# Routed experts: rounding of heavy and first units in two parts, counts in bf16, an early root, and half of the sort among the first expert matmuls

### What does this kernel compute?

```python
def _moe_sublayer(x, ffn_norm_g, w_router_group, ...):
    ht = _rms(x, ffn_norm_g).reshape(B * S, D)                       # 256 x 2048
    g_prob = jax.nn.softmax(ht @ w_router_group + b_router_group)
    p_group, g_sel = lax.top_k(g_prob, 1)                            # one of 4 groups for each token
    e_logit = (ht @ w_router_expert + b_router_expert).reshape(T, 4, 4)[jnp.arange(T), g_sel[:, 0]]
    top_val, top_idx = lax.top_k(e_logit, 2)                         # two of its 4 experts
    w_top = jax.nn.softmax(top_val) * p_group
    combine = ...                                                    # 256 x 16, two weights in a row
    for e in range(16):                                              # D_EXPERT = 256
        hid = jax.nn.silu(ht @ w_expert_gate[e]) * (ht @ w_expert_up[e])
        y = y + combine[:, e:e + 1] * (hid @ w_expert_down[e])
    return x + y

def rglru_block(u, w_in, conv_w, conv_b, ...):
    proj = u @ w_in                                                  # the "a_in" units
    xr = causal_depthwise_conv(proj[..., D_RNN:], conv_w, conv_b)
    ...
```

### What does the change do?

The heavy units (every fourth, of expert and down units) and the first four expert units are rounded in two halves on ScalarE and on VectorE; TensorE waits for the first half at the start of the unit and for the second half in the middle. The first four expert units are also loaded in two halves, each after the read of its own group number instead of all four. The count takes its one-hot and its constants in bf16; the group's one-hot is written a second time in float32, and the clear of `vals` is gone. A root of one element is computed on ScalarE ahead of the last `take_tokens`. Sort steps 4 to 7 stand in the middle of expert units 0 to 3, and their rounding behind the rounding of units 2 to 5. In the recurrent layer, `take_xr(0)` moves from step 1 to step 2, behind the remainder of unit 4.

```diff
-        earlier, w = at("earlier", [P, P], w)
+        earlier, w = at("earlier", [P, P], w, BF16)
+        ones16, w = at("ones16", [P, P], w, BF16)
+        group16, w = at("group16", [P, 2, 4], w, BF16)
...
+        def halved(u):
+            return u < 4 or u % 4 == 0 and u < 96
+
+        def half_of(u):
+            return u if u < 4 else 3 + u // 4
...
-            at_rank = [sp.value_load(gid[0:1, r:r + 1], min_val=0, max_val=NGRP - 1) for r in range(4)]
+            at_rank = []
             for u in range(64):
                 k, j, q = U0["experts"] + u, u // 16, u % 16
+                if u < 4:
+                    at_rank.append(sp.value_load(gid[0:1, u:u + 1], min_val=0, max_val=NGRP - 1))
                 sp.wait_ge(unit_done, k - SLOTS + 1)
+                if u < 4:
+                    for half, landed in ((0, raw_half[u]), (1, raw_in[k % SLOTS])):
+                        sp.dma_start(raw[:, k % SLOTS, 1024 * half:1024 * half + 1024].rearrange("p (kt n) -> p kt n", n=256),
+                                     vg[0, :, ds(at_rank[u] * EPG, 1), 4 * half:4 * half + 4, :]
+                                     .rearrange("p e kt n -> p (e kt) n")).then_inc(landed, 16)
+                    continue
                 sp.dma_start(raw[:, k % SLOTS, :].rearrange("p (kt n) -> p kt n", n=256),
                              (vg if q < 8 else vu)[q // 4 % 2, :, ds(at_rank[q % 4] * EPG + j, 1), :, :]
                              .rearrange("p e kt n -> p (e kt) n")).then_inc(raw_in[k % SLOTS], 16)
...
-                o, g0, g1 = psx[:, 0, :], r4[:, 0, 0, :], r4[:, 0, 1, :]
-                pe.matmul(o[:, 0:4], ones[:, :], g0, start=True, stop=False)
-                pe.matmul(o[:, 0:4], ones[:, :], g1, start=False, stop=True)
+                o, g0, g1 = psx[:, 0, :], group16[:, 0, :], group16[:, 1, :]
+                pe.matmul(o[:, 0:4], ones16[:, :], g0, start=True, stop=False)
+                pe.matmul(o[:, 0:4], ones16[:, :], g1, start=False, stop=True)
                 pe.matmul(o[:, 4:8], earlier[:, :], g0, start=True, stop=True)
-                pe.matmul(o[:, 8:12], ones[:, :], g0, start=True, stop=False)
+                pe.matmul(o[:, 8:12], ones16[:, :], g0, start=True, stop=False)
                 pe.matmul(o[:, 8:12], earlier[:, :], g1, start=False, stop=True).then_inc(count_mm, 1)
...
-            for t in range(8):
+            for t in range(4):
                 sort(t)
...
+                if halved(u):
+                    pe.wait_ge(lo_half, half_of(u) + 1)
+                else:
+                    pe.wait_ge(lo_ready, k + 1)
                 if q < 4 and j:
                     pe.wait_ge(hidz_done, 5 * (j - 1) + RANKS[r][-1][1] + 1)
...
+                    if kk == 4 and halved(u):
+                        pe.wait_ge(lo_ready, k + 1)
...
                     if kk == 3:
-                        if u == 5:
+                        if u < 4:
+                            sort(4 + u)
+                        elif u == 5:
                             turn_onehot()
...
-                pe.wait_ge(lo_ready, k + 1)
+                if r:
+                    pe.wait_ge(lo_ready, k + 1)
+                else:
+                    pe.wait_ge(lo_half, half_of(64 + u) + 1)
...
                 for f in range(2):
+                    if f and r == 0:
+                        pe.wait_ge(lo_ready, k + 1)
...
+            act.activation(sq[:, 1, 0, 0:1], ones[:, 0:1], ACT.Sqrt)
             take_tokens(7)
...
-            for t in range(4):
-                sorted_hi(t)
-            hi_c(U0["experts"])
-            sorted_hi(4), sorted_hi(5)
-            hi_c(U0["experts"] + 1)
-            sorted_hi(6), sorted_hi(7)
+            def hi_routed(u):
+                k = U0["experts"] + u
+                if not halved(u):
+                    hi_c(k)
+                else:
+                    if u < 4:
+                        act.wait_ge(raw_half[u], 16)
+                    else:
+                        act.wait_ge(raw_in[k % SLOTS], k // SLOTS * 16 + 16)
+                    act.activation(high[:, k % SLOTS, 0:UW // 2], raw[:, k % SLOTS, 0:UW // 2], ACT.Copy).then_inc(hi_half, 1)
+                    if u < 4:
+                        act.wait_ge(raw_in[k % SLOTS], k // SLOTS * 16 + 16)
+                    act.activation(high[:, k % SLOTS, UW // 2:UW], raw[:, k % SLOTS, UW // 2:UW], ACT.Copy).then_inc(hi_ready, 1)
+
+            sorted_hi(0), sorted_hi(1)
+            hi_routed(0)
+            sorted_hi(2), sorted_hi(3)
+            hi_routed(1)
...
-                hi_c(U0["experts"] + u + 2)
+                hi_routed(u + 2)
+                if u < 4:
+                    sorted_hi(4 + u)
...
-                hi_c(U0["down"] + u + 2)
+                hi_routed(64 + u + 2)
...
             link(dve.tensor_scalar(earlier[:, :], causal16, 0.0, None, ALU.is_lt))
+            dve.memset(ones16[:, :], 1.0)
...
-                tt(one_hot, key, over4(top), ALU.is_equal)
+                if done is None:
+                    tt(one_hot, key, over4(top), ALU.is_equal)
+                else:
+                    dve.tensor_tensor(one_hot, key, over4(top), ALU.is_equal).then_inc(done, 1)
...
             group, e4 = r4[:, 0, :, :], r4[:, 1, :, :]
-            first_best(group, r4[:, 2, :, :], rl[:, :, 0:4], r1[:, 0, :], r1[:, 1, :])
+            first_best(group16[:, :, :], r4[:, 2, :, :], rl[:, :, 0:4], r1[:, 0, :], r1[:, 1, :], grouped)
+            tt(group, r4[:, 2, :, :], over4(r1[:, 1, :]), ALU.is_equal)
             dve.tensor_tensor(e4, rl[:, :, 0:4], over4(r1[:, 0, :]), ALU.subtract).then_inc(comb_z, 1)
-            dve.wait_ge(comb_z, 1)
-            dve.memset(vals[:, :, :], 0.0).then_inc(grouped, 1)
...
-            for t in range(4):
-                sorted_low(t)
-            lo_c(U0["experts"])
-            sorted_low(4), sorted_low(5)
-            lo_c(U0["experts"] + 1)
-            sorted_low(6), sorted_low(7)
+            def lo_routed(u):
+                k = U0["experts"] + u
+                if not halved(u):
+                    lo_c(k)
+                    return
+                for half, c, ready, done in ((0, half_of(u), hi_half, lo_half), (1, k, hi_ready, lo_ready)):
+                    w = slice(UW // 2 * half, UW // 2 * half + UW // 2)
+                    dve.wait_ge(ready, c + 1)
+                    dve.tensor_tensor(low[:, k % SLOTS, w], raw[:, k % SLOTS, w], high[:, k % SLOTS, w].bitcast(F32),
+                                      ALU.subtract).then_inc(done, 1)
+
+            sorted_low(0), sorted_low(1)
+            lo_routed(0)
+            sorted_low(2), sorted_low(3)
+            lo_routed(1)
...
-                lo_c(U0["experts"] + u + 2)
+                lo_routed(u + 2)
+                if u < 4:
+                    sorted_low(4 + u)
...
-                lo_c(U0["down"] + u + 2)
+                lo_routed(64 + u + 2)
...
-                if u < 20 and u % 2:
+                if u == 2:
+                    take_xr(0)
+                elif 2 < u < 20 and u % 2:
                     take_xr(u // 2)
-                elif u < 40 and u % 2:
+                elif 20 <= u < 40 and u % 2:
                     take_gate((u - 21) // 2)
```

More of the change, by code:

```diff
@@ L308, in mixer_moe_rnn_attention @@
         hi_ready, lo_ready = sem("hi_ready"), sem("lo_ready")
+        hi_half, lo_half = sem("hi_half"), sem("lo_half")
+        raw_half = [sem(f"raw_half{k}") for k in range(4)]
         unit_done = sem("unit_done")
@@ L1984, in _, with first_best @@
             peak = lambda o, x: link(dve.tensor_reduce(o, x, AX.X, ALU.max))
-            def first_best(one_hot, key, x, best, top):
+            def first_best(one_hot, key, x, best, top, done=None):
                 peak(best, x)
```

### Where does the old version spend its time?

How to read it: one execution, slowest core, us unless ns; L and a number is a source line. 1 busy time by engine, 2 the same in 40 slices (tenths; PEclk the granted TensorE clock), 3 DMA queues, 4 the chain that set the end, 5 groups by cost and what they waited for, 6 DMA issues and landing times.

```text
span 3428.7 us, 59580 instructions
## 1 busy us (share of the span) xinstructions
PE 3295.0 (96%) x25854; PEld 3198.0 (93%) x25854; DVE 1888.0 (55%) x1680; ACT 1490.3 (43%) x1522; POOL 182.6 (5%) x162
## 2 busy tenths in 40 slices
PE   7999999899998999999999999999999999999998
PEld 7898788898878999999999999999988999999998
DVE  6654545566667655554444544555676544545454
ACT  4334444455554674443333434433454433434342
POOL 1140000000011220100000000100000000000001
PEclk8999999999999999999999999999999999999999
DMA  5544344488775445555555555555434666665664
GB/s 183 187 140 127 121 123 138 141 262 272 257 271 171 142 138 177 172 178 172 176 179 172 174 178 175 173 171 170 151 123 136 184 186 188 190 185 184 187 188 139
DMA packets 554399, 598.50 MB, mean 175 GB/s; under 512 B 11728, under 2 KB 533200, under 8 KB 554224
## 3 DMA queue, kind: packets, MB, share of 16 engines
q1 hardware_dynamic: 550176, 588.42, 54.7%
q0 software_dynamic: 1552, 5.92, 0.6%
q10 hardware_dynamic: 2496, 1.56, 0.2%
HBM read 593.76 MB, written 2.10 MB: 174 GB/s over the span
## 4 chain that ended last, share of the span: by engine, by line
PE 80%; DVE 8%; ACT 5%; DMA 4%; issue 2%; SPq 0%; POOL 0%; ACTq 0%; DVEq 0%; POOLq 0%
PE acc L530 22%; PE acc L534 22%; PE acc L532 22%; DVE low L1671 3%; ACT high L1165 3%; PE psx L1012 1%; DMA raw<-in_w_expert_up 1%; DMA raw<-in_w_expert_gate 1%; PE acc L921 1%; DMA raw<-in_w_expert_down 1%; PE acc L923 1%; PE acc L922 1%; ACT probs L1278 1%; PE psx L750 1%; PE psx L996 1%
## 5 line engine op out<-in xcount | busy, mean ns | idle before, releaser
L530 PE MATMUL acc<-gh,high 128*128 128x256 f32 (+1 forms) x4416 | 916.9, 289 | 33.9 <-DVE low L1671 30.1
L1671 DVE TENSOR_TENSOR low<-raw,high 128x2048 fp32r<-128x2048 f32 x290 | 672.1, 2321 | 481.5 <-ACT high L1165 480.6
L534 PE MATMUL acc<-gh,low 128*128 128x256 f32 (+1 forms) x4416 | 899.1, 285 | 0.0
L532 PE MATMUL acc<-gl,high 128*128 128x256 f32 (+1 forms) x4416 | 899.0, 285 | 0.0
L1927 DVE TENSOR_TENSOR low<-raw,high 128x2048 fp32r<-128x2048 f32 x264 | 605.3, 2293 | 408.0 <-ACT high L1344 408.0
L1165 ACT ACTIVATE high<-raw 128x2048 fp32r<-128x2048 f32 x290 | 554.2, 1914 | 423.1 <-DMA raw<-in_a_w_in 66.0
L530 PEld LDWEIGHTS acc<-gh,high 128*128 128x128 f32 x4416 | 692.5, 190 | 43.8 <-issue 23.7
L1344 ACT ACTIVATE high<-raw 128x2048 fp32r<-128x2048 f32 x264 | 505.3, 1914 | 519.3 <-DMA raw<-in_mlp_w 511.4
L532 PEld LDWEIGHTS acc<-gl,high 128*128 128x128 f32 x4416 | 692.6, 190 | 0.0
L534 PEld LDWEIGHTS acc<-gh,low 128*128 128x128 f32 x4416 | 687.4, 189 | 0.0
L530 PE MATMUL acc<-fh,high 128*128 128x272 f32 (+1 forms) x2048 | 414.2, 283 | 0.0
(11 more groups left out here) (422 smaller groups left out, 3434.4 us busy)
## 6 DMA issues: line engine op xcount, KB each, us to landing
raw<-in_mlp_w SPq DMA_DIRECT2D x256, 1024.0 KB, 5.6
raw<-in_w_in SPq DMA_DIRECT2D x60, 1024.0 KB, 5.2
raw<-in_a_w_in SPq DMA_DIRECT2D x40, 1024.0 KB, 5.2
raw<-in_w_expert_gate SPq DMA_DIRECT2D x32, 1024.0 KB, 6.6
raw<-in_w_expert_up SPq DMA_DIRECT2D x32, 1024.0 KB, 6.3
raw<-in_w_expert_down SPq DMA_DIRECT2D x32, 1024.0 KB, 5.1
raw<-in_w_kv SPq DMA_DIRECT2D x32, 1024.0 KB, 5.5
raw<-in_a_w_out SPq DMA_DIRECT2D x20, 1024.0 KB, 5.0
```

The source lines that it names most:

```text
L530: pe.matmul(o[n], hw[:, k, c[n]], h, start=first, stop=False)
L532: pe.matmul(o[n], hw[:, k, c[n]], l, start=False, stop=False)
L534: m = pe.matmul(o[n], lw[:, k, c[n]], h, start=False, stop=last)
L1671: dve.tensor_tensor(low[:, slot, :], raw[:, slot, :], high[:, slot, :].bitcast(F32), ALU.subtract)\
```

### How long did it take before?

| what | value |
|---|---|
| time, median of 3 runs | 3429.84 us (3424.12 to 3432.81) |
| the profiled execution's own time | 3430.53 us |
| its span in the profile | 3428.7 us |
| busy: TensorE, VectorE, ScalarE | 96%, 55%, 43% of the span |
| mean granted TensorE clock | 0.985 |
| DMA, mean over the span | 175 GB/s |
| 751 to 815 us (expert units): TensorE busy, DMA share, rate | 58.34 of 64 us, 0.82, 263 GB/s |
| 911 to 973 us (down units): TensorE busy, DMA share, rate | 57.77 of 62 us, 0.77, 271 GB/s |
| 641 to 664 us (head of the routed layer): TensorE busy, granted clock | 13.28 of 23 us, 0.78 |
| TensorE waits for `low` at the down matmuls (L965) | 4.2 us in 4 (acc), 3.0 us in 3 (psx) |

### What did the forecast say?

The prediction took TensorE in the expert and down stages to be bounded by a loop through one buffer slot. Its terms, 22 + 3 + 2 = 27 us, gave 3403 us, range 3389 to 3417.

### Did it help?

The kernel now needs 0.97% less time.

The changed kernel takes 3399.85 us (median of 6 runs, 3391.76 to 3402.30) against 3432.22 us before (6 runs): ratio 0.9903, 95% interval 0.9887 to 0.9919, some 33 us. The profiled execution of after took 3392.14 us with a span of 3390.3.

The account below looks back on a forecast made before the run.

Parts of the forecast that it names:

- The loop: Expert and down stages: the loop through the heavy unit's one slot loses some 2.1 us a turn; 22 us won.
- The ceiling of 27.2 us: Expert and down matmuls: at most 27.2 us won, from TensorE's waits of 20.0 and 7.2 us.
- TensorE's start on half of the unit: Heavy units: TensorE starts once half is rounded, after about 0.97 plus 1.15 us instead of 4.23.
- The head: Head of the routing: table load off the path, shorter count and moved half of the sort, together 3 us.
- The count of group members: Head of the routing: the count that VectorE awaits for 2.39 us loses perhaps 1 us.
- the early root: Head of the routing: the 1.28 us ScalarE table load leaves the path.
- The moved half of the sort: Head: moving half of the sort gains little more, as VectorE's remainders and shares fill the next 20 us.
- The vector step of the recurrent layer: Behind the stage: take_xr no longer precedes an awaited remainder; later remainders come late, so 2 of 4 us stay.
- The transfers taking the gain back: Strongest way to slower: transfers near their limit take back the loop's gain; 3436 us with delayed first units; slower 0.04.
- the first units delayed: Same slower case, 3436 us: doubled ScalarE and VectorE instructions and the scattered sort delay the first units; slower 0.04.
- The sum of 27 us: Whole kernel: 22 for the loop, 3 at the head, 2 behind the stage, giving 3403 us.

### Why the prediction held, and where its terms were off

**The main cause.** With four buffer slots and a heavy unit (48 matmuls on TensorE in an expert unit, where the others have 24) in every fourth place, each heavy unit waited for its own slot: load 5.6 us, ScalarE 1.93, VectorE 2.30, matmuls, and only then the next load. Cutting ScalarE's and VectorE's work on heavy units in two took TensorE's waits out of that loop and is 22.8 us of the 33: 18.4 in the expert units from the ninth on (222.82 to 204.42 us) and 4.4 in the down units (121.91 to 117.52). That is shown from both sides: the halves alone, put into the kernel before, brought it from 3433.1 to 3407.9 us, and the changed kernel with the heavy units whole again took 3423.0.

**The loop: 22 us forecast, at most 27.2, with TensorE's own work as the next bound.** 22.8 measured. The bound was right: TensorE is busy for 60.84 of 61 us in such a stretch. The ceiling of 27.2 us was the sum of TensorE's waits for the remainder. It was not reached, as 1.2 us of it is the wait of a light down unit that stands as before, 1.4 us of new waits stand at light units and 2.0 us on the way out of the sort, and the first two heavy units belong to the head. That 22 came within a microsecond is in part luck: TensorE's idle time in these two stretches fell from 26.1 to 5.2 us, by 20.9. Most of what is left of the 22.8 would be one piece of 3.4 us that the kernel before ran at half clock behind a wait of 1.99 us (889.1 to 892.5 us, granted clock 0.50), some 1.7 us by an estimate (half of the 3.4); the forecast did not count it.

**TensorE's start on half of the unit as the reason.** This half of the mechanism was given too much. With TensorE waiting for both halves the kernel still took 3405.0 us and kept 16.4 of the 22.8 us: the overlap of ScalarE's second half with VectorE's first, about 0.97 us a turn (half of ScalarE's 1.93), covers most of a wait that was about 1.3 us. The early start is the other 6.4.

The Trainium skill, "Perfetto Trace Analysis", section "Optimizing Scalar/DVE Operations", says that where ScalarE and VectorE aren't saturated but cause bubbles on other engines, breaking up instructions may let work be done sooner. The trace agrees: VectorE was busy for 40 and ScalarE for 34 of 64 us before, and with the halves TensorE's idle time in the expert units from the ninth on fell from 19.8 to 2.0 us.

**The head: 3 us forecast.** The head is the stretch from the last transposes of the tokens to the start of the ninth expert unit. It gave 6.3, the term that was most off. The count of group members was put at "perhaps 1 us" and measured 2.39. Of this 2.03 are its five tiny matmuls, which had started 0.43 us apart in float32 (at half clock) and start 0.03 us apart in bf16 (at full clock), and 0.36 the count's earlier start, without the clear ahead of it. The step before it, from the addition into `hT` to the reciprocal of the norm's root, went from 4.41 to 3.48 us, so the early root gave 0.93 of the 1.28 that were counted; ScalarE now waits 0.24 us for VectorE's sum, which had run beside the table load.

The moved half of the sort was said to gain "little more", as VectorE's work would fill the next 20 us. With all eight sort steps put back ahead of the first expert matmul the head took 52.21 us instead of 49.36, in one profile, and about 1.7 of these 2.9 us (an estimate, half of 3.4) are again a piece of 3.4 us at half clock. So what the move is worth by itself stays open. What the prediction missed is that the head had waits and clock to give back: before, TensorE stood 2.09 us ahead of the fourth expert unit and then ran it at half clock. Stretch, its length, busy time and count of TensorE, weight loads, VectorE, ScalarE and GpSimd, then granted clock (0.57), DMA share and GB/s:

```profile
677.00:681.00 4.00, 3.51 (x16) 3.51 (x17) 3.55 (x16) 1.50 (x2) 0.00 (x0) 0.57 0.94 307
```

In the changed kernel the fourth unit, which lies in the stretch from 664 to 672 us, had the full clock:

```profile
664.00:672.00 8.00, 7.31 (x63) 7.12 (x62) 7.49 (x23) 5.58 (x8) 0.00 (x0) 1.00 0.89 280
```

With the sort put back, and likewise with the first four expert units loaded, rounded and awaited whole, waits of 1.86 to 2.55 us stood in the head again, and in each kernel one of them came with a piece at half clock.

The Trainium skill, "ScalarE: Activation LUTs", section "What ACT_TABLE_LOAD costs", gives 1283 ns for the load and about 2.66 us with a drain behind it. The trace agrees on the load (1.28 us) and not on the drain: the root started 1.30 us after the load did (643.93 to 645.23). By the Trainium skill's whole figure the head would have won 2.66 us there; the measured 0.93 decides.

**The vector step of the recurrent layer, moved behind a remainder: 4 us won and 2 given back.** About 3.6 stayed. TensorE's wait at this place fell from 9.2 to 5.2 us; that later remainders would come late and take half of it back did not happen: over eight profiles the stretch to the output units took 284.8 us on average with the step in its old place and 281.2 in the new one.

**The transfers taking the gain back** was the way to slower. They came closer, with a DMA share of up to 0.91, but did not last longer: the median load took 6.3 us before and 5.7 (gate weights) and 6.4 us (up weights) after. The waits at light units rose only from 1.2 to 2.6 us. Nor were the first units delayed, as the head became 6.3 us shorter.

The sum of 27 us against 33 is thus short by the head (3.3), the vector step (1.6) and the loop (0.8). That the time itself came nearer, 3403 us forecast and 3399.85 measured, is luck: the forecast started from 3429.84 us, and over the six runs of the comparison the kernel before took 3432.22.

### What carries over to other kernels?

When large and small units take turns through a ring of buffers and the period of the sizes is the number of buffers, follow one slot, not the stream: load, conversions and use of the largest unit form a loop of their own, and its excess over the busiest engine's work is what can be won. Cutting two conversions in a row into halves wins up to the shorter half by overlap alone, without touching the consumer; letting the consumer start early is the second, smaller step. For terms of a few microseconds compare landmarks around the change in the traces, as the total may hide them.

### What had not been expected of the hardware

- Six kernels with the same code up to that point (the changed one and five made from it) reached the last transposes of the head between 637.99 and 645.57 us in their profiles, a spread of 7.6 us. A change of 4 us further on could not be read from the time (3397.0 with the step put back, 3399.85 without), and could from the trace.
- A short wait was sometimes followed by a stretch at half clock. With the heavy units whole, TensorE waited 1.89 us ahead of the heavy unit at 775.3 us, and its matmuls then started 0.21 us apart until 779.4 (granted clock 0.51), where 0.12 is usual. Most waits of the loop had no such sequel: behind another wait of 1.89 us, ahead of the heavy unit at 889.5 us, the granted clock stayed at 1.00 (chain of waits, start us, us, what):

```profile
775.31 0.39 PE acc L944
...
776.05 0.18 PE acc L945
776.24 0.22 PE acc L946
776.46 0.21 PE acc L944
...
779.44 0.14 PE acc L946
779.59 0.12 PE acc L944
```

- Five float32 matmuls with four columns took 2.30 us in the head at half clock (647.68 to 649.98), bf16 ones at full clock 0.27 (642.32 to 642.59). The two clocks differ by a factor of two; the times differ by more than eight.
